# Rotating TensorE's loop over the recurrent rounds of a two-block model kernel

## The chip, the cores and the metric

One core of a Trainium2 chip runs the whole program. The metric is the device time of one execution in microseconds (us). The kernel before takes 2520.01 us, the median of three executions (2519.85 to 2521.83). A change of 0.2%, about 5 us, is about what a measurement of this kernel can tell from none.

## The reference

The first block of the model ends in a feed-forward part and begins with another; between them stands a mixer whose first branch is a recurrence over 512 tokens in 16 heads of 64 channels:

```python
def step(state, inp):
    r_t, w_t, k_t, v_t, a_t, b_t = inp
    sa = jnp.einsum('bhvk,bhk->bhv', state, a_t)
    state = (state * w_t[:, :, None, :] + sa[..., None] * b_t[:, :, None, :]
             + v_t[..., None] * k_t[:, :, None, :])
    return state, jnp.einsum('bhvk,bhk->bhv', state, r_t)
...
w = -jax.nn.softplus(-(w0 + jnp.tanh(wd) @ w2)) - 0.5
a = jax.nn.sigmoid(a0 + ad @ a2)
g = jax.nn.sigmoid(gd) @ g2
kk = kk / jnp.maximum(jnp.sqrt(jnp.sum(kk * kk, axis=-1, keepdims=True)), 1e-12)
...
y = ((wkv - mean) * lax.rsqrt(var + GN_EPS)).reshape(B, S, RWKV_WIDTH) * ln_w + ln_b
return (y + bonus.reshape(B, S, RWKV_WIDTH)) * g
```

The three products with `w2`, `a2` and `g2` are the low-rank products below, `kk` is the key divided by its length, and the last two lines are the closing normalization of a round. A second model of two layers follows the first block.

## The kernel before, in words

All weights come as one stream of 512 KB blocks of eight 128x128 tiles. SyncE loads a block into one of two RAW buffers, ScalarE rounds it to WHI (`round_block`, line 324, two halves), GpSimd writes the rest WLO = RAW - WHI (line 2795, two halves), and TensorE multiplies a tile in three matmuls of 512 columns: WHI by the high part of the input, WHI by the low part, WLO by the high part. `block_ready` (line 345) waits until both halves of WLO are written.

The recurrence is worked out in chunks of 64 tokens. A round takes two pairs of heads (p = 0 and 1), so there are four rounds; TensorE, ScalarE and VectorE each have a hardware loop over them (`Fori`, lines 982, 1212, 1320), and count semaphores tell each engine how far the others are. The order within a round is written out by hand, one list for each engine. Into TensorE's list are woven six streamed blocks (`streamed(0)` to `streamed(5)`) that project the inputs of the next round, and twelve blocks of another product (`modulation`).

The places that matter for the change:

- **End of a round.** TensorE finishes `streamed(5)` and then spreads the reciprocal deviations over a bank with `spread("varb", p)` (line 1056), eight small matmuls for each pair. VectorE follows with `n0_p`, `n1_p`, `n2_p` and `yf_p` (lines 1324 and 1332) for p = 0 and then p = 1. `n0_p` reads the bank that `varb` wrote.
- **Turn of the loop** at line 982, on TensorE.
- **Beginning of a round.** `low_ranks(p)` (lines 1036 to 1039) waits for `n0_p` of the round before, since it writes the bank that `n0_p` reads, and for the low-rank weights. Then `streamed(0)` (lines 1014 to 1016), then `kkss` (`token_sums`, line 1048), which waits for ScalarE's squares `kksq_p`; then `streamed(1)`, then the spread `kkb` (line 1056 again), which waits for VectorE's reciprocals `kkinv_p` (line 1336).
- **VectorE's list** from `n0_0` to `kkinv_0` has no choice of order: the closing normalization of two pairs, the modulation sums, six token shifts (lines 1324 and 1328), two scans (line 1391) with a difference each, then `kkmax` (line 1332) and `kkinv`.
- **ScalarE's list** begins a round with a wait for `yf_1`, then three activations of the low-rank results for each pair and `kksq_p`; `raw(q)` rounds the block after next when a streamed block is done and copies the result.

Of the kernel before, what the change touches and what calls it, by code (L numbers as in the profile page):

```python
# [30 lines left out]
P = 128  # L31
# [4 lines left out]
KT = D // P  # L36
# [10 lines left out]
PAIRS = RW_HEADS // 2  # L47
W_LORA, A_LORA, G_LORA = 64, 64, 160
# [198 lines left out]
def block_kernel(nc, xT, ctxT, vec, square, first, levels, trig, lora, wstream, outT):  # L247
    nblocks = wstream.shape[0]
    with ExitStack() as ctx:
        sem = lambda name: ctx.enter_context(nc.semaphore(name))  # L250

        class K:
            pe, act, dve = Counter(sem("tensor_steps")), Counter(sem("scalar_steps")), Counter(sem("vector_steps"))
# [8 lines left out]
        const_in, first_in, levels_in, lora_in, vec_in, ctx_in, trig_in, sin_in, out_done = (  # L262
            sem(n) for n in ("const_in", "first_in", "levels_in", "lora_in", "vec_in", "ctx_in", "trig_in", "sin_in", "out_done"))
        tensor_ready, vector_ready = sem("tensor_ready"), sem("vector_ready")
# [4 lines left out]
        def fixed(name, shape, dt=F32):  # L269
            t = nc.alloc_sbuf_tensor_at(name, shape, dt, offset=at[0])  # L270
            at[0] += -(-int(np.prod(shape[1:])) * 4 // 32) * 32
            return t
        X = fixed("X", [P, KT, T])
        RAW = fixed("RAW", [P, 2, UNITS * P])
        WHI = fixed("WHI", [P, 2, UNITS * P], F32R)
        WLO = fixed("WLO", [P, 2, UNITS * P], F32R)
# [31 lines left out]
        bank = [psum[i // 2][:, i % 2, :] for i in range(8)]  # L308
# [17 lines left out]
        def tile_of(t, slot, u, m=P):  # L326
            return t[:, slot, u * P:u * P + m]
# [16 lines left out]
        def block_ready(pe, q, i=0, nb=0):  # L344
            pe.wait_ge(split, 2 * (q + 1) + i * (2 * nb))
# [445 lines left out]
        LD = ra("LD", [P, 3, T])  # L791
        W3S = ra("W3S", [P, 2, 3 * P])
# [39 lines left out]
        SETS = [PairSet(p, ra) for p in range(2)]  # L832
# [7 lines left out]
        TWO = range(2)  # L840
        STREAMED, MODS, LOOP_BLOCKS = ROUND_ORDER.count("S"), ROUND_ORDER.count("M"), len(ROUND_ORDER)
        S_AT, M_AT = ([n for n, kind in enumerate(ROUND_ORDER) if kind == which] for which in "SM")
# [33 lines left out]
        def h_hi(t):  # L876
            return HHI[:, t, :]

        def h_lo(t):
            return HLO[:, t, :]  # L880
# [82 lines left out]
        def each_unit(pe, out, lhs, rhs):  # L963

            mm = None
            pe.sem_inc(tensor_ready)
            for n in range(CHUNKS):
                for h in range(2):
                    s = slice(h * HD, h * HD + HD)
                    mm = pe.matmul(out(s, n), lhs(s, n), rhs(s, n), start=True, stop=True)  # L970
            return mm

        def rwkv_tensor(pe, st):
            st.enter(pe, "pe")
            A, V, S = st.act, st.dve, st.pe
# [3 lines left out]
            unit = lambda t: lambda s, n: t[s, n * CHUNK:(n + 1) * CHUNK]  # L979
            wide = lambda lo, hi: lambda s, n: (lo if n < HALF else hi)[s, (n % HALF) * 2 * CHUNK:(n % HALF + 1) * 2 * CHUNK]  # L980
            mat = lambda t: lambda s, n: t[s, n, 0:CHUNK]
            with pe.Fori(0, PAIRS // 2) as i:
                def modulation(m):


                    half = m % 2
                    if half == 0:
                        if m:
                            turn(m // 2 - 1)
                        pe.wait_ge(*(A.at(f"row{m // 2 - 1}", i) if m else V.before("mods", i)))  # L990
                    block_ready(pe, st.b0 + M_AT[m], i, LOOP_BLOCKS)
                    slot, out = (st.b0 + M_AT[m]) % 2, bank[7][0:4, 0:ROW]
                    for u in range(KT // 2):
                        kt, cols = half * (KT // 2) + u, slice(u * ROW, (u + 1) * ROW)
                        pe.matmul(out, CHL[:, kt, :], WHI[:, slot, cols], start=kt == 0, stop=False)
                        mm = pe.matmul(out[0:2], CHL[:, kt, 0:2], WLO[:, slot, cols], start=False, stop=kt == KT - 1)
                        if u == KT // 2 - 1:
                            mm.then_inc(k.blocks_used, 1)
                        yield
                def turn(g):  # L1000
# [3 lines left out]
                        mm = pe.matmul(bank[7][:, ROW + 4 * (2 * g + n):ROW + 4 * (2 * g + n) + 4], ROWS[0:4, n * P:(n + 1) * P], eye[0:4, 0:4],  # L1004
                                       start=True, stop=True)
                    mm.then_inc(*S.inc(f"turn{g}"))
                def streamed(q):

                    b, out = S_AT[q], bank[5 if q in (1, 3) else 6]
                    pe.wait_ge(*(A.before("pb5", i), A.at("gg_1", i), A.at("pb0", i), A.at("pb1", i), A.at("pb2", i), A.at("pb4", i))[q])  # L1010
                    block_ready(pe, st.b0 + b, i, LOOP_BLOCKS)
                    slot, last = (st.b0 + b) % 2, KT - 1
                    for u in range(KT):
                        pe.matmul(out, tile_of(WHI, slot, u), h_hi(u), start=u == 0, stop=False)
                        pe.matmul(out, tile_of(WHI, slot, u), h_lo(u), start=False, stop=False)
                        mm = pe.matmul(out, tile_of(WLO, slot, u), h_hi(u), start=False, stop=u == last)
                        if u == last:
                            mm.then_inc(k.blocks_used, 1)
                        yield
                def whole(*blocks):  # L1020
                    for block in blocks:
                        for _ in block:
                            pass
# [2 lines left out]
                        next(block)  # L1026
                def unit_products(out, lhs, rhs, name):
                    each_unit(pe, out, lhs, rhs).then_inc(*S.inc(name))
                def low_ranks(p):

                    d = SETS[p]
                    pe.wait_ge(*V.before(f"n0_{p}", i))
                    if p == 0:
                        pe.wait_ge(lora_in, 16 + i * 16)
                    pe.sem_inc(tensor_ready)
                    pe.matmul(d.B[0], W3S[0:W_LORA, p, 0:P], LD[0:W_LORA, 0, :], start=True, stop=True).then_inc(*S.inc(f"zw_{p}"))
                    pe.matmul(d.B[1], W3S[W_LORA:P, p, 0:P], LD[W_LORA:P, 0, :], start=True, stop=True).then_inc(*S.inc(f"za_{p}"))
                    pe.matmul(d.B[2], W3S[:, p, P:2 * P], LD[:, 1, :], start=True, stop=False)
                    pe.matmul(d.B[2], W3S[:, p, 2 * P:3 * P], LD[:, 2, :], start=False, stop=True).then_inc(*S.inc(f"g_{p}"))
                def head_sums(name, p, out, src, *waits):  # L1040
                    for w in waits:
                        pe.wait_ge(*w)
                    pe.matmul(out, heads, src, start=True, stop=True).then_inc(*S.inc(f"{name}_{p}"))
# [6 lines left out]
                def spread(name, p, *waits):  # L1050
                    for w in waits:
                        pe.wait_ge(*w)
                    pe.sem_inc(tensor_ready)
                    for b in range(BLOCKS):
                        for h in range(2):
                            mm = pe.matmul(SETS[p].B[0][h * HD:(h + 1) * HD, b * P:(b + 1) * P],
                                           ROOT[:, p, 2 * b + h:2 * b + h + 1].to_broadcast([P, HD]), eye, start=True, stop=True)
                    mm.then_inc(*S.inc(f"{name}_{p}"))
# [80 lines left out]
                    mm.then_inc(*S.inc(f"o_{p}"))  # L1139


                low_ranks(0)
                low_ranks(1)
                whole(streamed(0))
                for p in TWO:
                    token_sums("kkss", p, SETS[p].E1, A.at(f"kksq_{p}", i))
                whole(streamed(1))
                for p in TWO:
                    spread("kkb", p, V.at(f"kkinv_{p}", i))
                whole(streamed(2))  # L1150
                head_sums("bonus", 0, SETS[0].B[1], SETS[0].RK[:, :], V.at("rk_0", i))
                whole(streamed(3))
# [51 lines left out]
                whole(tail)  # L1204
                for p in TWO:
                    spread("varb", p, V.at(f"rinv_{p}", i))

        def rwkv_scalar(act, st):
            A, V, S = st.act, st.dve, st.pe
# [396 lines left out]
        for u in range(NU):  # L1606
            b = u + 1
# [1189 lines left out]
        @block.tensor  # L2797
        def _(pe):
            ffn_tensor(pe, ffn1)
            pe.wait_ge(first_in, 16)  # L2800
            lora_tensor(pe, lora_st)
            rwkv_tensor(pe, pairs_st)
            attention_in_tensor(pe, att_in)
            attention_tensor(pe, att)
            merge_tensor(pe, merge)
            out_tensor(pe, ffn2)
            ffn_tensor(pe, ffn2)
            pe.wait_ge(trig_in, 16)
            for n, L in enumerate(layers):
                win_tensor(pe, L, layers[n - 1].out if n else ffn2.down)  # L2810
                small_tensor(pe, L)
                heads_tensor(pe, L)
                out2_tensor(pe, L)
            final_tensor(pe, final)
# [261 lines left out]
```

## Time and profile before

| what | value |
|---|---|
| time, median of three | 2520.01 us |
| the profiled execution | 2520.45 us, span 2518.7 us |
| TensorE matmul / weight load busy | 96% / 78% of the span |
| VectorE / ScalarE / GpSimd busy | 48% / 42% / 35% |
| mean granted TensorE clock | 0.990 of full speed |
| instruction fetches (queue q8) | 136 packets, 2.23 MB (16 KB each) |
| the four recurrent rounds | 431.74 us to about 951 us of the span |

Busy shares are means over the whole program. For this change only the stretches around the three turns of TensorE's loop count, near 559, 691 and 821 us, and the entry at 431.74 us. A line that ends in a number in square brackets gives the engine's idle time before the instruction and what the profile takes for its end.

### The profile page before, as it was taken

The numbers are of one execution on the slowest core, as the hardware profiler recorded it, in microseconds if no ns is written. First come the engines' busy times: TensorE is split into PE (matmuls) and PEld (weight loads), VectorE is DVE, ScalarE is ACT, GpSimd is POOL, SyncE is SP. The second block draws the span as 40 slices with busy tenths as digits, with TensorE's granted clock in tenths as the row PEclk, the third lists the DMA queues.
The fourth block names the chain that finished last, engine by engine and source line by source line (L and its number), as shares of the span: only waits on it lengthen the run. The fifth ranks groups of instructions, "written<-read, shape, count | busy, mean of one in ns | idle before, by whom it ended". The sixth has DMA issues, their size and how long they took to land.

```text
span 2518.7 us, 48369 instructions
## 1 busy us (share of the span) xinstructions
PE 2420.7 (96%) x18418; PEld 1975.4 (78%) x18418; DVE 1214.9 (48%) x2005; ACT 1066.9 (42%) x2160; POOL 889.4 (35%) x674
## 2 busy tenths in 40 slices
PE   8999999999999999999999999999999989998998
PEld 6888887878878787787887888888877668786776
DVE  3222225536363637555232223127668774777774
ACT  4233335434444444465343333233436652444662
POOL 3444554343424243223654444542321003333003
PEclk9999999999999999999999999999999999999999
DMA  4333333231313132212332323322110001222002
GB/s 147 94 98 99 101 104 95 66 95 58 94 58 103 58 95 75 67 44 71 107 135 84 100 92 100 102 83 66 59 50 26 2 1 51 66 70 73 10 2 76
DMA packets 52009, 187.45 MB, mean 74 GB/s; under 512 B 5760, under 2 KB 6016, under 8 KB 51712
## 3 DMA queue, kind: packets, MB, share of 16 engines
q1 hardware_dynamic: 50688, 180.69, 23.5%
q10 hardware_dynamic: 1152, 4.26, 0.5%
q8 instruction: 136, 2.23, 0.4%
q14 instruction: 33, 0.27, 0.0%
HBM read 182.83 MB, written 2.10 MB: 73 GB/s over the span
## 4 chain that ended last, share of the span: by engine, by line
issue 63%; POOL 23%; PE 10%; DVE 2%; POOLq 1%; ACT 1%; DMA 0%; SPq 0%; DVEq 0%; ACTq 0%
POOL WLO L2795 22%; PE psum L338 2%; PE psum L340 2%; PE psum L339 2%; PE psum L2528 1%; PE psum L2505 1%; PE psum L2543 1%; DVE MX L2615 1%; POOLq L2791 1%; PE psum L2511 1%; POOLq L2794 0%; ACT PX L2581 0%; DMA RAW<-in_wstream 0%; PE psum L2158 0%; DVE OUT L2739 0%
## 5 line engine op out<-in xcount | busy, mean ns | idle before, releaser
L2795 POOL TENSOR_TENSOR WLO<-RAW,WHI 128x512 fp32r<-128x512 f32 x664 | 883.5, 1353 | 1604.3 <-ACT WHI L324 1604.3
L324 ACT ACTIVATE WHI<-RAW 128x512 fp32r<-128x512 f32 x668 | 384.4, 623 | 992.8 <-PE psum L340 774.2
L338 PE MATMUL psum<-HHI,WHI 128*128 128x512 f32 x848 | 335.7, 396 | 17.3 <-POOL WLO L2790 9.6
L340 PE MATMUL psum<-HHI,WLO 128*128 128x512 f32 x848 | 331.6, 391 | 0.0
L339 PE MATMUL psum<-HLO,WHI 128*128 128x512 f32 x848 | 331.6, 391 | 0.0
L338 PEld LDWEIGHTS psum<-HHI,WHI 128*128 128x128 f32 x848 | 160.2, 189 | 53.0 <-POOL WLO L2790 9.6
L339 PEld LDWEIGHTS psum<-HLO,WHI 128*128 128x128 f32 x848 | 160.4, 189 | 34.2 <-issue 1.2
L340 PEld LDWEIGHTS psum<-HHI,WLO 128*128 128x128 f32 x848 | 160.1, 189 | 33.9
L2581 ACT ACTIVATE PX<-psum,NM 128x512 f32<-128x512 f32 (+1 forms) x216 | 121.0, 565 | 93.6 <-DVE NM L2618 80.3
L338 PE MATMUL psum<-H2XHI,WHI 128*128 128x512 f32 x336 | 138.8, 413 | 3.8 <-POOL WLO L2795 2.8
L338 PE MATMUL psum<-GHI,WHI 128*128 128x512 f32 x352 | 137.1, 390 | 0.0
L340 PE MATMUL psum<-GHI,WLO 128*128 128x512 f32 x352 | 137.0, 389 | 0.0
L339 PE MATMUL psum<-GLO,WHI 128*128 128x512 f32 x352 | 136.9, 389 | 0.0
L339 PE MATMUL psum<-H2XLO,WHI 128*128 128x512 f32 x336 | 132.4, 394 | 0.0
L340 PE MATMUL psum<-H2XHI,WLO 128*128 128x512 f32 x336 | 132.2, 393 | 0.0
L754 DVE TENSOR_TENSOR psum<-psum,FRSTD 128x512 f32<-128x512 f32 x44 | 30.7, 698 | 189.7 <-PE psum L340 189.6
L2615 DVE TENSOR_REDUCE MX<-psum 128x1 f32<-128x512 f32 (+1 forms) x216 | 107.8, 536 | 24.0 <-PE psum L2511 15.9
L2528 PE MATMUL psum<-SQC,PX 128*128 128x128 f32 x624 | 89.0, 280 | 21.4 <-ACT PX L2581 13.7
L2284 DVE SCALAR_TENSOR_TENSOR psum<-CIN,VEC,psum 128x783 f32<-128x783 f32 (+1 forms) x116 | 104.0, 897 | 3.9
L2528 PEld LDWEIGHTS psum<-SQC,PX 128*128 128x128 f32 x624 | 65.5, 141 | 43.3 <-issue 41.5
L778 DVE SCALAR_TENSOR_TENSOR X<-psum,X 128x512 f32 x16 | 11.1, 691 | 166.4 <-PE psum L340 166.4
L752 DVE TENSOR_TENSOR psum<-psum,FRSTD 128x512 f32<-128x512 f32 x44 | 30.7, 699 | 108.8 <-PE psum L340 102.2
(441 smaller groups left out, 5142.4 us busy)
## 6 DMA issues: line engine op xcount, KB each, us to landing
RAW<-in_wstream SPq DMA_DIRECT2D x333, 512.0 KB, 3.6
X<-in_xT SPq DMA_DIRECT2D x8, 256.0 KB, 6.0
W3S<-in_lora ACTq DMA_DIRECT2D x5, 384.0 KB, 3.2
out_T<-OUT SPq DMA_DIRECT2D x3, 512.0 KB, 2.7
XC<-in_ctxT ACTq DMA_DIRECT2D x1, 1024.0 KB, 5.0
TRIG<-in_trig ACTq DMA_DIRECT2D x1, 960.0 KB, 8.1
FCC<-in_first SPq DMA_DIRECT2D x1, 576.0 KB, 8.1
RAW<-in_wstream SPq DMA_DIRECT2D x2, 256.0 KB, 4.7
```

The costliest lines, as they stand in the source:

```text
L324: act.activation(WHI[:, q % 2, half], RAW[:, q % 2, half], ACT.Copy).then_inc(rounded, 1)
L338: pe.matmul(out, tile_of(WHI, slot, u), hi(kt), start=first and last[0], stop=False)
L339: pe.matmul(out, tile_of(WHI, slot, u), lo(kt), start=False, stop=False)
L340: mm = pe.matmul(out, tile_of(WLO, slot, u), hi(kt), start=False, stop=end and last[1])
L752: dve.tensor_tensor(gate, gate, FRSTD[:, :], ALU.mult).then_inc(*st.dve.inc(f"gate{n}"))
L754: dve.tensor_tensor(up, up, FRSTD[:, :], ALU.mult).then_inc(*st.dve.inc(f"up{n}"))
L2284: ins = dve.scalar_tensor_tensor(out=acc[i] if s < CONV_K - 1 else CACC[:, i, 0:span], in0=CIN[:, i, s:s + span], scalar=weight, in1=acc[i ...
L2505: pe.matmul(SCORES[a][:, at:at + w], QAM[:, i * 2 + a, qs], KAM[:, i * 2 + a, at:at + w], start=True, stop=True)\
L2528: mm = pe.transpose(TURNED[a][:, b * P:(b + 1) * P], PX[:, a, b * P:(b + 1) * P], eye)
L2581: act.activation(PX[:, a, c], SCORES[a][:, c], ACT.Exp, scale=scale_of(kind), bias=NM2[:, u % COLS:u % COLS + 1], accum_out=DEN2[:, cols]) ...
L2615: dve.tensor_reduce(MX2[:, cols], SCORES[a][:, c], AX, ALU.max).then_inc(*V.inc(f"mx{z}{u}"))
L2795: pool.tensor_tensor(WLO[:, s, half], RAW[:, s, half], WHI[:, s, half].bitcast(F32), ALU.subtract).then_inc(split, 1)
```

## The change

TensorE's loop is rotated. Its turn moves from the beginning of a round into the middle of `streamed(0)`: after four of that block's eight tiles. A new function `beginning` holds the low-rank products of both pairs and the first half of the block; it stands once ahead of the loop, with the half block first, and at the end of each round for the next one, with the half block last. The loop makes three passes instead of four, and the last round is written out behind it, without a next beginning. So the loop is turned twice where it was turned three times, and TensorE's program is longer by a round. The other engines' lists and loops stay as they are.

```diff
-            with pe.Fori(0, PAIRS // 2) as i:
+            AHEAD = KT // 2
+            def round_of(i, more):
...
-                def streamed(q):
+                def streamed(q, units=range(KT)):
...
-                    pe.wait_ge(*(A.before("pb5", i), A.at("gg_1", i), A.at("pb0", i), A.at("pb1", i), A.at("pb2", i), A.at("pb4", i))[q])
-                    block_ready(pe, st.b0 + b, i, LOOP_BLOCKS)
+                    if q:
+                        pe.wait_ge(*(A.at("gg_1", i), A.at("pb0", i), A.at("pb1", i), A.at("pb2", i), A.at("pb4", i))[q - 1])
+                        block_ready(pe, st.b0 + b, i, LOOP_BLOCKS)
...
-                low_ranks(0)
-                low_ranks(1)
-                whole(streamed(0))
+                whole(streamed(0, range(AHEAD, KT)))
...
+                if more:
+                    beginning(i, 1)
+
+            def beginning(i, ahead):
+
+                def half_block():
+                    b = ahead * LOOP_BLOCKS + S_AT[0]
+                    block_ready(pe, st.b0 + b, i, LOOP_BLOCKS)
+                    slot = (st.b0 + b) % 2
+                    for u in range(AHEAD):
+                        pe.matmul(bank[6], tile_of(WHI, slot, u), h_hi(u), start=u == 0, stop=False)
+                        pe.matmul(bank[6], tile_of(WHI, slot, u), h_lo(u), start=False, stop=False)
+                        pe.matmul(bank[6], tile_of(WLO, slot, u), h_hi(u), start=False, stop=False)
+                if not ahead:
+                    half_block()
+                for p in TWO:
+                    d = SETS[p]
+                    if ahead:
+                        pe.wait_ge(*V.at(f"n0_{p}", i))
+                    if p == 0:
+                        pe.wait_ge(lora_in, 16 + 16 * ahead + i * 16)
+                    pe.sem_inc(tensor_ready)
+                    pe.matmul(d.B[0], W3S[0:W_LORA, p, 0:P], LD[0:W_LORA, 0, :], start=True, stop=True).then_inc(*S.inc(f"zw_{p}"))
...
+                if ahead:
+                    pe.wait_ge(*A.at("pb5", i))
+                    half_block()
+            beginning(0, 0)
+            with pe.Fori(0, PAIRS // 2 - 1) as i:
+                round_of(i, True)
+            round_of(PAIRS // 2 - 1, False)
```

## Rows read from the trace of the kernel before

**Rows 1.** Timeline of TensorE, second round: start us, duration us, instruction [idle before].

```profile
557.33 1.97 PE L1056 MATMUL psum<-SQC,ROOT 128*64 128x128 f32 x32
562.20 1.19 PE L1036 MATMUL psum<-LD,W3S 64*128 64x512 f32 x1 [2.90 <-DVE DV L1324]
...
570.54 0.80 PE L1014 MATMUL psum<-HHI,WHI 128*128 128x512 f32 x1
571.17 0.40 PE L1015 MATMUL psum<-HLO,WHI 128*128 128x512 f32 x1
...
576.41 1.84 PE L1048 MATMUL psum<-SQC,E 128*128 128x2 f32 x16
...
583.75 1.97 PE L1056 MATMUL psum<-SQC,ROOT 128*64 128x128 f32 x32
```

**Rows 2.** Sequencer of TensorE, two loops' branches: ns min/median/max, first and last start.

```profile
L982 PEldq COMPARE_BRANCH  x4: 76/3392/3628, 558.2 to 950.1; - x4
...
L605 PEldq COMPARE_BRANCH  x20: 76/208/241, 56.7 to 1551.7; - x20
```

**Rows 3.** Timeline of TensorE, third and fourth rounds.

```profile
689.03 1.97 PE L1056 MATMUL psum<-SQC,ROOT 128*64 128x128 f32 x32
693.56 0.66 PE L1036 MATMUL psum<-LD,W3S 64*128 64x512 f32 x1 [2.56 <-DVE DV L1324]
...
713.87 1.97 PE L1056 MATMUL psum<-SQC,ROOT 128*64 128x128 f32 x32
...
819.10 1.97 PE L1056 MATMUL psum<-SQC,ROOT 128*64 128x128 f32 x32
...
844.10 1.97 PE L1056 MATMUL psum<-SQC,ROOT 128*64 128x128 f32 x32
```

**Rows 4.** Timeline of VectorE: third round's beginning, then two instructions of other rounds.

```profile
690.17 0.69 DVE L1324 TENSOR_TENSOR DV<-DV,psum 128x512 f32<-128x512 f32 x1 [3.37 <-PE psum L1056]
...
691.65 1.63 DVE L1324 TENSOR_TENSOR DV<-DV,BON 128x512 f32<-128x512 f32 x1
...
694.04 0.68 DVE L1324 TENSOR_TENSOR DV<-DV,psum 128x512 f32<-128x512 f32 x1
...
712.85 0.20 DVE L1336 RECIPROCAL ROOT<-ROOT 128x8 f32<-128x8 f32 x1
...
581.28 0.20 DVE L1336 RECIPROCAL ROOT<-ROOT 128x8 f32<-128x8 f32 x1
...
842.89 0.20 DVE L1336 RECIPROCAL ROOT<-ROOT 128x8 f32<-128x8 f32 x1
```

**Rows 5.** Sequencer of TensorE, lines 1046 and 1010, in windows of single rounds.

```profile
L1046 PEldq ALU_OP  x1: 32/32/32, 572.3 to 572.3; - x1
...
L1010 PEldq FUSED_REGOPS  x1: 43/43/43, 432.0 to 432.0; - x1
...
L1010 PEldq FUSED_REGOPS  x1: 42/42/42, 696.6 to 696.6; - x1
```

**Rows 6.** Timeline of ScalarE, third round: the two squares.

```profile
701.96 1.34 ACT L1216 ACTIVATE E<-RKV,VEC 128x512 f32<-128x512 f32 x2
```

**Rows 7.** Timeline of GpSimd: entry, then two blocks of the third round.

```profile
424.88 2.54 POOL L2795 TENSOR_TENSOR WLO<-RAW,WHI 128x512 fp32r<-128x512 f32 x2 [2.90 <-ACT WHI L324]
...
707.58 3.35 POOL L2795 TENSOR_TENSOR WLO<-RAW,WHI 128x512 fp32r<-128x512 f32 x2 [14.84 <-ACT WHI L324]
714.82 2.54 POOL L2795 TENSOR_TENSOR WLO<-RAW,WHI 128x512 fp32r<-128x512 f32 x2 [3.89 <-ACT WHI L324]
```

**Rows 8.** Busy us by stretch: length, PE, PEld, DVE, ACT, POOL, clock, DMA share, GB/s.

```profile
431.74:436.30 4.56, 4.56 (x8) 1.53 (x8) 4.08 (x6) 2.39 (x3) 1.56 (x1) 0.63 0.35 110
436.30:438.80 2.50, 2.50 (x9) 1.00 (x9) 2.35 (x4) 1.95 (x4) 0.00 (x0) 1.00 0.04 16
561.40:568.20 6.80, 6.00 (x10) 1.99 (x12) 5.61 (x13) 2.60 (x4) 0.00 (x0) 0.50 0.29 83
694.50:698.00 3.50, 3.50 (x6) 1.17 (x4) 2.63 (x9) 0.73 (x1) 0.00 (x0) 0.51 0.32 124
```

More of the change, by code:

```diff
@@ L1006, in turn @@
                     mm.then_inc(*S.inc(f"turn{g}"))
-                def streamed(q):
+                def streamed(q, units=range(KT)):
                     b, out = S_AT[q], bank[5 if q in (1, 3) else 6]
-                    pe.wait_ge(*(A.before("pb5", i), A.at("gg_1", i), A.at("pb0", i), A.at("pb1", i), A.at("pb2", i), A.at("pb4", i))[q])
-                    block_ready(pe, st.b0 + b, i, LOOP_BLOCKS)
+                    if q:
+                        pe.wait_ge(*(A.at("gg_1", i), A.at("pb0", i), A.at("pb1", i), A.at("pb2", i), A.at("pb4", i))[q - 1])
+                        block_ready(pe, st.b0 + b, i, LOOP_BLOCKS)
                     slot, last = (st.b0 + b) % 2, KT - 1
-                    for u in range(KT):
+                    for u in units:
                         pe.matmul(out, tile_of(WHI, slot, u), h_hi(u), start=u == 0, stop=False)
@@ L1028, in unit_products @@
                     each_unit(pe, out, lhs, rhs).then_inc(*S.inc(name))
[L1029 to L1039, printed above, removed]
                 def head_sums(name, p, out, src, *waits):
@@ L1206, in rwkv_tensor @@
                     spread("varb", p, V.at(f"rinv_{p}", i))
+                if more:
[19 more added lines that the diff above has]
+                    pe.matmul(d.B[0], W3S[0:W_LORA, p, 0:P], LD[0:W_LORA, 0, :], start=True, stop=True).then_inc(*S.inc(f"zw_{p}"))
+                    pe.matmul(d.B[1], W3S[W_LORA:P, p, 0:P], LD[W_LORA:P, 0, :], start=True, stop=True).then_inc(*S.inc(f"za_{p}"))
+                    pe.matmul(d.B[2], W3S[:, p, P:2 * P], LD[:, 1, :], start=True, stop=False)
+                    pe.matmul(d.B[2], W3S[:, p, 2 * P:3 * P], LD[:, 2, :], start=False, stop=True).then_inc(*S.inc(f"g_{p}"))
+                if ahead:
[5 more added lines that the diff above has]
+            round_of(PAIRS // 2 - 1, False)
         def rwkv_scalar(act, st):
```

## The prediction, as it was written before the result

> **What bounds the kernel now.** The page comes first: TensorE is busy 96% of the span at a clock of 0.990, so the program as a whole is TensorE's, and only a stretch in which TensorE stands still can give something back. Four such stretches touch the edit: the entry of the loop and its three turns. TensorE's timeline shows what a turn looks like: the last spread of a round runs from 557.33 for 1.97 us, then nothing until 562.20, 2.90 us of idle [rows 1]; the next turn shows 2.56 us [rows 3]. The timeline blames VectorE's `n0_0`. The reader should not take that over: in the third round `n0_0` starts at 690.17 and takes 0.69 us, so it is done at 690.86, before the spread itself ends at 691.00, and TensorE starts 2.7 us later [rows 3, 4]. The view of the sequencer's own instructions has the answer: the branch at line 982 takes 3.39 us in the median and 3.63 at most, and 76 ns in its shortest case, while the branch of the loop at line 605 takes 208 ns [rows 2]. So it is the branch back over a whole round that holds TensorE.
>
> The third view is VectorE's timeline at the same place. From `n0_0` at 690.17 to `kkinv_0`, which ends at 713.05, it runs 30 instructions one behind the other, with no idle over 0.31 us [rows 4]. TensorE's spread `kkb` needs `kkinv_0` and starts at 713.87 [rows 3]. Counted from V, the end of the `varb` spread (559.30, 691.00, 821.07), `kkb` starts at V+24.45, V+22.87 and V+23.03, and `kkinv_0` is done at V+22.18, V+22.05 and V+22.02 [rows 1, 3, 4]. This is what decides the case: TensorE loses its time at the turn, but VectorE's chain, which the edit doesn't touch, ends only 2.3, 0.8 and 1.0 us ahead of the place where TensorE needs it.
>
> **The change part by part.** The sum is made against the profiled execution, 2520.45 us (span 2518.7 us, 1.75 us around it), 0.44 above the median of the runs.
>
> *The branch.* It moves behind twelve matmuls of 512 columns, and one of three goes. How far the sequencer is ahead shows at line 1046: it gets there at 572.3, TensorE starts the instructions behind it at 576.41 [rows 1, 5]. At a pitch of 0.228 us ((576.41 - 571.17) / 23 [rows 1]) that is 18 matmuls. Behind the wait for `n0_1` stand 8 matmuls of the second low-rank set and the 12 of the half block, so the branch is reached when at most 18 are left. `n0_1` is done at 694.72, V+3.72 [rows 4]; the branch can begin by about V+5 and is back by V+8.4, and the half block lasts until V+9.45 (below). So I cost it at nothing, covered by those matmuls; without them it costs 3.4 us a turn.
>
> *After the branch.* The sequencer is held a second time: at line 1010, behind the two low-rank sets, it arrives 3.0 us after the turn's first matmul (696.6 against 693.56), in the first round, with no branch ahead, 0.3 us after it (432.0 against 431.74) [rows 3, 5, 8]. The loop's new top lies some 60 instructions further on, by count of the code. Whether a second hold still falls into the first matmuls is open: nothing, or, if it ends 3.3 us after the branch as now (696.6 against a branch back at 693.3), V+11.7 - V+9.45 = 2.25 us in the middle of the block. I take nothing, as a fetch brings 16 KB and the new top would be in the next one. The Trainium skill (Runtime: NRT & Kernel Launch, Instruction fetch mechanics) has the sequencer stream the following blocks by itself, so that crossing a block's boundary is mostly hidden. By that rule the second hold costs nothing at all; the rows above disagree with it for the block after a taken branch, and with them the sum could be 2.25 us a turn higher on TensorE's path.
>
> *TensorE's path after the turn.* The first low-rank set can start at V+0.1. In the first round a set took 4.56 us at a granted clock of 0.63 and 2.50 at 1.00 [rows 8]; with no idle ahead I take 2.50: V+2.6. The second set waits for `n0_1`: V+3.8 to V+6.3. Queued behind that wait are the half block and the branch; nobody else waits for them. The half block takes 0.63 us for the first matmul (571.17 - 570.54 [rows 1]) and 11 x 0.228, to V+9.45; its waits are covered, since block 0's WLO is written a block ahead and `pb5` is copied before. The second half ends at V+12.2. `kkss` needs ScalarE's squares, whose list starts only after `yf_1`; the first of the two is done at 701.96 + 0.67, V+11.6 [rows 6], just in time. From `kkss` to `kkb` it is 583.75 - 576.41 = 7.34 us [rows 1]: TensorE is ready for `kkb` at V+19.5.
>
> *Where the stall goes.* `kkinv_0` is late next. With its times as they are, and 0.1 for the wait, `kkb` starts at V+22.3, 22.15 and 22.1: gains of 2.15, 0.72 and 0.93, 3.8 us in all. That is the upper bound. But the WLO of the block after next now comes earlier. It starts 0.95 us after TensorE is through `streamed(1)` (714.82 against 713.87), for 2.54 us [rows 3, 7], so it would lie at V+20.45 to V+23.0, on VectorE's last difference, `kkmax` and `kkinv_0`. Where GpSimd writes WLO, VectorE's operations grow: `n2_0` takes 1.63 us where the like `n0_0` takes 0.69 [rows 4]. One such hit is 0.9 us, two are 1.8. With one the gain is 3.8 - 2.7 = 1.1 us, with two it is -1.6. I take one, since the chain is nearly through when the first half arrives.
>
> *The clock.* TensorE then stands idle from V+19.5 to about V+23, 2.6 to 3.9 us, ahead of `kkb`. At the old turns the granted clock fell to 0.50, the lower level of 1.2 GHz, over 6.8 us at the turn with 2.90 us of idle and over 3.5 us at the one with 2.56 [rows 1, 3, 8]. There the slow matmuls stood ahead of the wait for VectorE, and much of their price was hidden. Behind `kkb` nothing hides it: TensorE runs the next blocks without idle. The price of a fall is at most 4.56 - 2.50 = 2.06 us [rows 8]; at least 1.3, half of what is left of 3.4 us if it begins 0.8 before the work does, as at 561.40 against 562.20 [rows 1, 8]. I take 1.5 for each of three turns, 4.5 us (3.9 to 6.2).
>
> *The entry.* Block 0's WLO is written by 427.42 [rows 7], so TensorE starts at 431.74 as before, with the half block ahead of the low-rank sets. Some 3.4 of the first 4.56 us were at 1.2 GHz [rows 8]. At twice 0.228 seven and a half matmuls pass in that time, the others take 1.0 us, then 2 x 2.50 for the sets and 3.14 for the second half: `kkss` at 444.3. Before it came 576.41 - 570.54 = 5.87 us after 438.80, at 444.67 [rows 1, 8]. That is -0.3 us (nothing to -0.4).
>
> *The longer program* runs straight, its last round ahead of the same code as before: nothing; the untaken branch is 76 ns [rows 2].
>
> **Sum.** 2520.45 - 0.3 - 1.1 + 4.5 = 2523.55; against the median some 2523.1. I forecast 2523 us: no change that can be told.
>
> **The rivals.**
>
> - *The idle moves, the clock stays up.* As above without the falls: 2520.45 - 0.3 - 1.1 = 2519.05, with bounds of 2516.3 (no hit) and 2521.7 (two). For it: if TensorE arrives later at `kkb`, the idle is shorter than any that a fall followed here. Against it: 2.6 us and more is as long as at the old turns.
> - *The gain arrives in full.* VectorE's chain would have to end by V+19.4, 2.7 us sooner than in any of three turns. Then `kkb` starts at V+19.5: -4.95 - 3.37 - 3.53 - 0.3, 2508.3 us. Nothing in the rows shortens the chain; about 1.9 us of the third round's is GpSimd's hits from 707.58 on [rows 7], and they don't vanish by coming earlier, as VectorE has no idle to take them.
> - *Slower: the block's WLO pushes `kkinv_0` back.* Two hits make `kkb` start at V+24, the idle over 4 us, every fall at its full price: 2520.45 - 0.3 + 1.6 + 6.2 = 2527.9. It decides from the point at which the first half of WLO begins before `kkmax` is through (V+21.8); at V+20.45 it does.
> - *The second hold remains.* 2.25 us of idle in the middle of the block in two turns: TensorE is ready for `kkb` at V+21.75, with a fall of the clock there at about V+23.5. With 0.9 won at the first turn, 0.7 lost at the second, and the last turn, without a branch, as forecast (1.5 lost): 2520.45 - 0.3 + 1.3 = 2521.5.
>
> **How the numbers follow.** Forecast 0.45, clock stays up 0.25, slower 0.12, second hold 0.10, full gain 0.08. Below 2515 lie the full gain and a hundredth of the second case: faster 0.09. Above 2525 lie the slower case and about a quarter of the forecast, whose bounds go to 2528: slower 0.24. No change 0.67. The range of 2515.5 to 2527 leaves out the full gain and the upper end of the slower case. The forecast's own range is 2520 to 2528.
>
> **What would show it.** The branch at line 982 still takes about 3.4 us, twice, with no idle behind it; the first low-rank set starts within 0.2 us of the spread's end; the second still waits for `n0_1`; an idle of 2.6 to 3.9 us ahead of `kkb`, ended by VectorE's reciprocal, and a granted clock of 0.50 behind it. VectorE's time from `n0_0` to `kkinv_0` would be 22.9 us (690.17 to 713.05) or up to two hits longer. The prediction is wrong if that chain gets shorter, if TensorE idles inside `streamed(0)`, or if no fall follows the idle.

## The result, and the profile after

The changed kernel takes 2528.88 us (median of 8 executions, 2525.51 to 2531.12) where the kernel before took 2519.93 (8 executions, 2517.78 to 2522.09): a ratio of 1.0035, with a 95% interval of 1.0026 to 1.0044. That is slower by some 9 us, more than a measurement of this kernel can mistake for nothing, and above the range of the prediction. The profiled execution has a span of 2526.5 us, 7.8 us longer than before. From the head of its page (busy us, share of the span, instructions; then packets, MB and share of the queue that fetches instructions):

```profile
PE 2419.1 (96%) x18418; PEld 1977.5 (78%) x18418; DVE 1221.1 (48%) x2005; ACT 1066.6 (42%) x2160; POOL 893.7 (35%) x674
...
q8 instruction: 131, 2.15, 0.3%
```

The page tells nothing of the loss; the stretches around the turns do. TensorE's timeline of the second round, the answer to [rows 1] (the spread of `varb` and of `kkb` is now line 1047, `kkss` line 1039, the low-rank sets begin at line 1218, the half block is lines 1206 to 1208), and two lines of the third and fourth rounds:

```profile
556.68 1.97 PE L1047 MATMUL psum<-SQC,ROOT 128*64 128x128 f32 x32
558.84 0.66 PE L1218 MATMUL psum<-LD,W3S 64*128 64x512 f32 x1 [0.19 <-issue]
...
562.53 0.66 PE L1218 MATMUL psum<-LD,W3S 64*128 64x512 f32 x1 [0.65 <-DVE DV L1346]
...
565.01 0.79 PE L1206 MATMUL psum<-HHI,WHI 128*128 128x512 f32 x1
...
570.91 1.84 PE L1039 MATMUL psum<-SQC,E 128*128 128x2 f32 x16
...
582.95 0.66 PE L1047 MATMUL psum<-SQC,ROOT 128*64 128x128 f32 x3 [4.63 <-DVE ROOT L1354]
...
715.83 1.08 PE L1047 MATMUL psum<-SQC,ROOT 128*64 128x128 f32 x7 [4.62 <-DVE ROOT L1354]
...
848.82 1.09 PE L1047 MATMUL psum<-SQC,ROOT 128*64 128x128 f32 x8 [4.60 <-DVE ROOT L1354]
```

The turn's idle is gone: 0.19 us behind the spread, 0.65 us ahead of the second set. The idle stands ahead of `kkb` instead, 4.6 us in each of the rounds 2 to 4. The branch is as long as it was [rows 2], but nothing waits for it:

```profile
L1226 PEldq COMPARE_BRANCH  x3: 83/3287/3349, 563.7 to 829.6; - x3
```

The view by windows shows the idle of the second round, then the spread `kkb` of the three rounds (length, busy us of TensorE, weight loads, VectorE, ScalarE and GpSimd, then the granted clock, the DMA share and GB/s):

```profile
578.31:582.95 4.64, 0.01 (x2) 0.03 (x1) 4.54 (x7) 4.46 (x8) 3.35 (x2) 0.97 0.03 13
582.95:586.10 3.15, 3.15 (x30) 3.15 (x32) 1.18 (x3) 0.13 (x1) 0.00 (x0) 0.51 0.45 166
715.83:719.20 3.37, 3.37 (x32) 3.29 (x32) 1.40 (x3) 0.15 (x1) 0.00 (x0) 0.50 0.47 156
848.82:852.40 3.58, 3.58 (x33) 3.26 (x33) 1.52 (x3) 0.16 (x1) 0.00 (x0) 0.52 0.43 151
```

While TensorE stands, VectorE is busy for 4.54 of 4.64 us: it is the engine that is late. Behind the idle the granted clock is 0.50 to 0.52, the lower of its two levels (1.2 GHz), so the spread takes 3.5 to 3.6 us where it took 1.97. What VectorE and GpSimd do in that time, from their timelines:

```profile
579.83 1.57 DVE L1346 TENSOR_TENSOR SG<-CSUM,SG 128x512 f32<-128x512 f32 x1
581.33 1.23 DVE L1354 TENSOR_SCALAR ROOT<-ROOT 128x8 f32<-128x8 f32 x1
582.60 0.20 DVE L1358 RECIPROCAL ROOT<-ROOT 128x8 f32<-128x8 f32 x1
582.72 0.17 DVE L1354 TENSOR_SCALAR ROOT<-ROOT 128x8 f32<-128x8 f32 x1
```

```profile
571.96 3.76 POOL L2817 TENSOR_TENSOR WLO<-RAW,WHI 128x512 fp32r<-128x512 f32 x2 [11.55 <-ACT WHI L324]
579.19 3.35 POOL L2817 TENSOR_TENSOR WLO<-RAW,WHI 128x512 fp32r<-128x512 f32 x2 [3.47 <-ACT WHI L324]
```

GpSimd's second WLO job (579.19 to 582.54) covers the last difference, 1.57 us where the like one takes 0.69, and `kkmax`, 1.23 us where the next `kkmax` takes 0.17. Both halves hit. The first of the two jobs was on the chain before, too (577.46 in the second round, 707.58 in the third [rows 7]); the second stood behind `kkb` (714.82 [rows 7]) and has now moved ahead of it. `kkinv_0` ends 24.15 us behind V, the end of the spread of `varb`, instead of 22.1.

One more idle is new. In the last round, which is now written out behind the loop, TensorE stops in the short products of the state steps, and the profile names nothing that it waits for ("issue"):

```profile
938.01 0.27 PE L1110 MATMUL psum<-VTOK,KTOK 64*64 64x64 f32 x2 [1.46 <-issue]
```

The idle begins at 936.56. In the microsecond before, the view of DMAs for the window from 935.5 to 936.0 has one packet of instructions (packets, MB, share):

```profile
q8 instruction: 1, 0.02, 11.5%
```

By rounds, all from TensorE's timelines: the rounds end at 959.31 us where they ended at 951.27, 8.04 us later. The first V is 0.66 us earlier. `kkb` stands at V+24.30, 24.28 and 24.27, against 24.45, 22.87 and 23.03: -0.15, +1.41, +1.24, or 2.5 us lost. From `kkb` to the next V it is 108.60, 108.72 and 110.49 us against 107.25, 107.2 and 107.2 [rows 1, 3]: 6.2 us lost. The rest of the program gives 0.24 back.

### The profile page after: what moved, and what is told of

Read it like the earlier page. It is cut to its first block, busy times and chain, and to the rows that moved or that the text cites. A ratio compares the mean times of both kernels' runs of the same rounds, so it can differ in the third digit from the quotient of the medians.

```text
span 2526.5 us, 48278 instructions
## 1 busy us (share of the span) xinstructions
PE 2419.1 (96%) x18418; PEld 1977.5 (78%) x18418; DVE 1221.1 (48%) x2005; ACT 1066.6 (42%) x2160; POOL 893.7 (35%) x674
## 4 chain that ended last, share of the span: by engine, by line
issue 63%; POOL 23%; PE 10%; DVE 2%; POOLq 1%; ACT 1%; DMA 0%; SPq 0%; DVEq 0%; ACTq 0%
POOL WLO L2817 22%; PE psum L338 2%; PE psum L340 2%; PE psum L339 2%; PE psum L2550 1%; PE psum L2527 1%; PE psum L2565 1%; DVE MX L2637 1%; POOLq L2813 1%; PE psum L2533 1%; POOLq L2816 0%; ACT PX L2603 0%; DMA RAW<-in_wstream 0%; PE psum L2180 0%; DVE OUT L2761 0%
```

## The experiments

The theory after the result had two parts, (1) two more hits of GpSimd on VectorE's chain make `kkb` late, and (2) the idle ahead of `kkb` lowers the clock behind it; the first experiment brought a third, (3) straight code is held, apart from the rotation. The rival to (1) was that VectorE's chain is late by itself, to (2) that the lower clock is free, to (3) that the last idle belongs to the rotation. In the table, V and `kkb` are read from TensorE's timeline of each kernel; the last column is the longest idle that only straight rounds have.

| kernel | us, median | ratio (95%) | `kkb` behind V, rounds 2, 3, 4 | `kkb` to next V | held |
|---|---|---|---|---|---|
| before | | | 24.45, 22.87, 23.03 | 107.25, 107.2, 107.2 | none |
| changed | 2528.88 | 1.0035 (1.0026 to 1.0044) | 24.30, 24.28, 24.27 | 108.60, 108.72, 110.49 | 1.46 |
| e1_straight | 2538.94 | 1.0076 (1.0062 to 1.0090) | 24.27, 24.27, 24.25 | 113.72, 110.88, 112.62 | 1.81, 1.13, 2.26 |
| e2_straight_fill | 2527.22 | 1.0028 (1.0019 to 1.0037) | 24.30, 24.28, 24.27 | 108.28, 108.52, 108.32 | 2.51, 1.03, 1.36, 1.14 |
| e3_late_round | 2520.19 | 0.9995 (0.9986 to 1.0004) | 22.32, 22.32, 22.30 | 108.78, 108.48, 107.90 | 0.57 |
| e4_early6 | 2511.46 | 0.9962 (0.9948 to 0.9976) | 24.34, 24.32, 24.31 | 103.32, 103.32, 106.47 | 1.44 |
| e5_fill | 2527.72 | 1.0034 (1.0021 to 1.0046) | 24.32, 24.28, 24.28 | 107.15, 107.41, 108.02 | 0.54 |
| e6_early4_late | 2509.53 | 0.9959 (0.9945 to 0.9972) | 22.34, 22.32, 22.30 | 104.39, 104.42, 105.22 | 0.58 |
| e7_before_early4 | 2520.39 | 0.9999 (0.9990 to 1.0008) | 27.17, 26.26, 27.47 | 104.45, 104.43, 104.63 | none |
| e8_last_out | 2524.19 | 1.0015 (1.0006 to 1.0025) | 22.96, 24.70, 24.27 | 107.45, 107.15, 110.59 | 1.72 |

Ratios are to the kernel before on the same chip: median 2520.16 us beside e1 to e4 and 2520.06 beside e5 to e8.

### e1_straight: no branch at all

```diff
-            with pe.Fori(0, PAIRS // 2) as i:
+            for i in range(PAIRS // 2):
```

> The kernel before with TensorE's four rounds written out and no loop, so no branch at all; otherwise its old order (both low-rank sets, then all of streamed(0)). Theory: VectorE's chain from n0_0 to kkinv_0 decides, and GpSimd's WLO stretches it when TensorE comes early. Then TensorE is ready for the kkb spread 19.7 us after V in rounds 2 to 4, as in the changed kernel, waits until about V+24.2, and the clock falls to 1.2 GHz behind it: 2526 to 2530 us, like the changed kernel, though every branch is gone. Rival: the program's layout and the branch decide (the changed kernel lost by instruction fetches in its longer program); then the 3.4 us of each of three branches come back: 2508 to 2515 us.

Measured: 2538.94 us, slower than either theory allowed. The turn's idle is gone here too, and `kkb` comes at V+24.27, as in the changed kernel, although nothing is rotated: the lateness belongs to TensorE's being early, not to the rotation. What neither theory held is in TensorE's timeline, here of the rounds 2, 3 and 4, in the middle of the state steps:

```profile
674.78 0.21 PE L1138 MATMUL psum<-QS,SS 64*64 64x64 f32 x1 [1.81 <-issue]
...
812.90 0.21 PE L1135 MATMUL psum<-MA,ZS 64*64 64x64 f32 x1 [1.13 <-issue]
...
948.13 0.21 PE L1138 MATMUL psum<-QS,SS 64*64 64x64 f32 x1 [2.26 <-issue]
```

Three holds, 5.2 us, and behind two of them the granted clock falls again, to 0.55 in the windows behind them (behind the one of 1.13 us it stays at 1.00):

```profile
674.78:682.30 7.52, 7.52 (x101) 6.41 (x102) 0.00 (x0) 1.75 (x3) 1.56 (x2) 0.55 0.23 72
948.13:951.95 3.82, 3.81 (x64) 3.70 (x64) 0.00 (x0) 0.30 (x1) 0.19 (x1) 0.55 0.43 144
```

So the hold of the changed kernel's last round is no single case, and part (3) was formed on this run.

### e2_straight_fill: the same, with the idle ahead of kkb filled

```diff
                 whole(streamed(1))
+                if not (isinstance(i, int) and i == 0):
+                    pe.wait_ge(*A.at("pb0", i))
+                    for _ in range(4):
+                        pe.matmul(bank[6], heads, FCC[:, FC["scan"]:FC["scan"] + T], start=True, stop=True)
                 for p in TWO:
                     spread("kkb", p, V.at(f"kkinv_{p}", i))
```

> The straight kernel, with four more fp32 matmuls of 512 columns in rounds 2 to 4 (constants into the bank that streamed(2) starts afresh; their result is used by nobody) between streamed(1) and the wait for the kkb spread. Each takes about 0.9 us, 3.6 of the 4.6 us of idle. Theory: the idle is only filled, so kkb starts at the same V+24.2, but the clock stays at 2.4 GHz and the spread takes 1.97 us, not 3.5: 1.4 us a round, 4.2 us less than the straight kernel. Rival: the fall costs nothing that another engine doesn't hide: no difference from the straight kernel, or more time by the added matmuls.

Measured: 11.7 us less than e1_straight, where 4.2 were expected. The clock stays at 1.00 behind `kkb` and, this time, behind the holds as well:

```profile
584.13:587.50 3.37, 3.37 (x38) 2.96 (x39) 2.14 (x4) 0.11 (x1) 0.00 (x0) 1.00 0.49 160
540.78:544.20 3.42, 3.42 (x67) 2.91 (x68) 0.00 (x0) 0.60 (x1) 0.00 (x0) 1.00 0.48 161
```

`kkb` is not earlier by 0.1 us (V+24.27 to 24.30), so everything won lies behind it: from `kkb` to the next V 12.1 us are saved in three rounds, of which 1.7 are shorter holds (5.2 against 3.5 us in the rounds 2 to 4) and 10.4 are five falls of the clock that don't come, some 2.1 us each. The expectation had counted the three behind `kkb` alone. In each of these rounds, what is left over the kernel before (1.03, 1.3 and 1.1 us) is the hold (1.03, 1.36, 1.14). Round 1, which has no filler, is the same code in both kernels; it was held for 2.51 us here and not at all in e1_straight.

### e3_late_round: GpSimd's job held back

GpSimd's job on the block after next starts when ScalarE has rounded that block; in ScalarE's list the rounding is moved behind the next five activations.

```diff
                 def raw(q):
                     block_out(act, st.b0 + S_AT[q], i, LOOP_BLOCKS)
-                    after(S_AT[q])
+                    if q != 1:
+                        after(S_AT[q])
...
+                after(S_AT[1])
                 since_before(0)
                 raw(2)
```

> The changed kernel with one step of ScalarE's list moved: the rounding of the block after streamed(1) (and with it GpSimd's WLO of that block) comes behind the two am1 activations, so that it no longer meets VectorE's last difference and kkmax. Theory: those two operations return from about 1.57 and 1.23 us to 0.69 and 0.17, kkinv_0 is done at V+22.2 and kkb starts 2 us earlier in rounds 2 to 4: 5.7 us less, 2523 us with the falls of the clock still there (an idle of 2.6 us), 2519 us if they go too. Rival: VectorE's chain is long for another reason: no difference from 2528.9 us.

Measured: 8.7 us less than the changed kernel. TensorE's timeline and, beside it, VectorE's and GpSimd's:

```profile
580.08 1.34 PE L1047 MATMUL psum<-SQC,ROOT 128*64 128x128 f32 x16 [2.65 <-DVE ROOT L1356]
```

```profile
578.92 0.69 DVE L1348 TENSOR_TENSOR SG<-CSUM,SG 128x512 f32<-128x512 f32 x1
579.53 0.16 DVE L1356 TENSOR_SCALAR ROOT<-ROOT 128x8 f32<-128x8 f32 x1
```

```profile
571.07 3.75 POOL L2819 TENSOR_TENSOR WLO<-RAW,WHI 128x512 fp32r<-128x512 f32 x2 [11.55 <-ACT WHI L324]
582.08 2.96 POOL L2819 TENSOR_TENSOR WLO<-RAW,WHI 128x512 fp32r<-128x512 f32 x2 [7.26 <-ACT WHI L324]
```

The second job starts at 582.08, behind `kkb`; the difference and `kkmax` are back at 0.69 and 0.16 us, and `kkb` comes at V+22.3 instead of 24.3 in all three rounds: the two hits cost 2.0 us a round, 6 us in the kernel. The idle is 2.65 us, what the prediction had without a hit. The other 2.7 us are a fall that doesn't come and a shorter hold. The windows of the three spreads:

```profile
580.08:583.12 3.04, 3.04 (x33) 2.71 (x33) 1.71 (x3) 2.96 (x5) 1.04 (x1) 0.62 0.02 5
711.18:714.46 3.28, 3.28 (x33) 3.11 (x33) 1.31 (x3) 2.96 (x5) 1.28 (x2) 0.58 0.00 0
841.96:843.93 1.97, 1.97 (x33) 1.80 (x33) 0.89 (x3) 1.97 (x4) 0.00 (x0) 1.00 0.03 8
```

After idles of 2.65, 2.66 and 2.64 us the clock falls twice and stays up once.

### e4_early6: the idle filled with the kernel's own work

```diff
                 whole(streamed(1))
+                third = streamed(2)
+                some(third, 6)
                 for p in TWO:
                     spread("kkb", p, V.at(f"kkinv_{p}", i))
-                whole(streamed(2))
+                whole(third)
```

> The changed kernel with the first six of streamed(2)'s eight tiles moved ahead of the kkb spread, on TensorE alone. They take 6 x 3 x 0.228 = 4.1 us and fill the idle of 4.6 us with work that is needed anyway. Theory: kkb starts at V+24.2 as now, with no fall of the clock, and 4.1 + 1.45 us a round come back in rounds 2 to 4: 16.6 us less, about 2512 us. Rival: what follows kkb waits for VectorE as well (bonus_0 for rk_0), so that the work moved ahead only opens a new idle behind it: at most the 4.4 us of the falls, 2524 us or more.

Measured: 2511.46 us, as expected, 17.4 less than the changed kernel and 0.38% under the kernel before. `kkb` is not a bit earlier (V+24.3, 0.6 us of idle left), but six tiles of the next block are done by then, and no fall follows; from `kkb` to the next V it is 103.32 us, 3.9 less than before, about what six tiles take (18 matmuls at a pitch of 0.228 us, 4.1 us). The last round has the hold of 1.44 us again, and a fall behind it (granted clock 0.50 from 923.86 to 927.27), 3.15 us together.

### e5_fill: filler in the changed kernel

The edit of e2_straight_fill in the changed kernel. There the round's number is a register within the loop, so the fillers stand in round 1 as well, where TensorE has no idle.

> The changed kernel as it is, with four filler products (fp32, written to a bank that is free, their result unused) in the idle before the kkb spread of rounds 2 to 4; no work of the kernel is moved. In the changed kernel TensorE stands 4.60 to 4.64 us there, the granted clock is 0.5 for 3.4 us behind it, and the way from kkb to the end of the round is longer by 1.35, 1.53 and about 1.5 us. Theory (the lower clock behind the idle is a part of the loss, beside the idle itself): the clock stays at 1.0 behind kkb, the spread takes 1.97 us instead of 3.5, kkb itself starts when it did (24.3 us after the end of the varb spread), and the time falls by about 4.4 us, to 2524.5, a ratio of 1.0018 to the kernel before. Rival (only VectorE's lateness counts; what follows kkb waits for other engines anyway): the clock stays up and the time stays at 2528.9, 1.0035.

Measured: 2527.72 us, by the time alone the rival. The trace tells it apart. The clock stays at 1.00 behind `kkb` (window from 585.70 to 589.00 us), and from `kkb` to the next V it is 107.15, 107.41 and 108.02 us instead of 108.60, 108.72 and 110.49: 5.2 us won, of which 0.9 is a shorter hold, so the three falls cost 4.3 us. But the fillers take 3.6 us, and in round 1 nothing hides them: `kkb` of that round comes at 453.74 instead of 451.50, and the first V 2.7 us later (561.38 against 558.64). It would be more, but at the entry of the rounds the granted clock stayed at 1.00 in this execution (431.41 to 435.00 us), where it was 0.68 in the changed kernel's (431.08 to 435.00). At the end of the rounds 2.5 us are left of the gain (956.84 against 959.31), and the rest of the program took 1.4 us longer in this execution. So the price of the falls is shown by the trace, and not by the time.

### e6_early4_late: both cures

The edits of e3_late_round and e4_early6 together, with 4 tiles instead of 6.

> The changed kernel with both cures at once: ScalarE's release of GpSimd's WLO job is held until behind its next activations, as in e3_late_round, and the first 4 of the 16 tiles of streamed(2) are put ahead of the kkb spread. In e3_late_round kkb starts 22.3 us after the end of the varb spread and TensorE stands 2.65 us for it, which is what 4 tiles of 0.655 us fill. Theory (VectorE's chain of 22.3 us and the idle are the whole of it): no idle over 0.1 us ahead of kkb, no lower clock behind it, a period of 22.3 + 107.25 - 2.6 = 127.0 us instead of 132.9 in the changed kernel and 130.1 in the kernel before; with an instruction fetch and a lower clock of some 3 us in the straight last round, as in e4_early6, the time is 2509 to 2510 (0.996). Rival (WLO's half block, pushed behind kkb, hits VectorE there on work that decides): a period no shorter than the 127.65 of e4_early6, and 2511.5 or more.

Measured: 2509.53 us, the fastest of all, 0.41% under the kernel before. TensorE comes to `kkb` without an idle of 0.1 us; the window before the spread of round 2, and the spread with what follows it:

```profile
577.20:579.77 2.57, 2.57 (x12) 1.85 (x11) 2.47 (x7) 1.67 (x4) 0.00 (x0) 1.00 0.12 46
579.77:583.20 3.43, 3.43 (x40) 3.00 (x40) 2.20 (x4) 2.97 (x5) 1.42 (x1) 1.00 0.02 5
```

V follows V in 126.7 us in the rounds 2 and 3; 127.0 were expected, 132.9 stand in the changed kernel. The job pushed behind `kkb` hits nothing that decides.

### e7_before_early4: the order without the rotation

The edit of e4_early6 with 4 tiles, in the kernel before.

> The kernel before, not rotated, with the first 4 tiles of streamed(2) ahead of the kkb spread; nothing else changed. There TensorE comes to kkb without an idle, so nothing is to be filled. Theory (the order is worth something only where the rotation has made TensorE early): kkb 2.6 us later in each round, the rest of streamed(2) 2.6 us shorter, the end of each round where it was; 2520, within 2 us of the kernel before. Rival 1 (the order alone is the gain seen in e4_early6, whatever the turn): 2509 to 2512. Rival 2 (what VectorE does behind kkb decides the round in this kernel): up to 2.6 us later in each of four rounds, 2530.

Measured: 0.9999. `kkb` comes 2.7 to 4.4 us later and the next V 2.5 to 2.8 us sooner behind it. The new order gives nothing where TensorE isn't early, and the rotation without it loses 0.35%. The two together give 0.4%.

### e8_last_out: only the last round outside the loop

```diff
-            with pe.Fori(0, PAIRS // 2) as i:
+            def one_round(i):
...
+            with pe.Fori(0, PAIRS // 2 - 1) as i:
+                one_round(i)
+            one_round(PAIRS // 2 - 1)
```

> One part of the change alone: the kernel before with its loop over three rounds and the fourth round written out straight behind it; not rotated, the branch of 3.4 us still stands before the second and third rounds. Theory (straight code is not free: the instruction fetch holds TensorE in the dense short products of the state steps, by 1.46 us in the last round of the changed kernel and by 1.1 to 2.5 us in seven rounds of the two straight kernels, with the clock sometimes lower behind it): rounds 2 and 3 as before; round 4 begins without the turn's idle of 2.7 us, so kkb waits for VectorE (4.6 us idle, lower clock behind it, 24.3 us after the spread), and a hold of 1 to 2.3 us stands near the end of the round; together 2522 to 2526 (1.001 to 1.0025). Rival (the longer program costs nothing, as the prediction took it): no hold in the last round; kkb where it was, a lower clock of 1.5 us behind it at most, 2520 to 2521.5 (1.000 to 1.0006).

Measured: 2524.19 us, within the theory's bounds. In the straight round, from TensorE's timeline:

```profile
846.25 1.12 PE L1056 MATMUL psum<-SQC,ROOT 128*64 128x128 f32 x8 [4.63 <-DVE ROOT L1335]
...
935.54 0.27 PE L1119 MATMUL psum<-VTOK,KTOK 64*64 64x64 f32 x2 [1.72 <-issue]
```

That is the whole last round of the changed kernel, without a rotation: the idle of 4.63 us, the lower clock behind it (0.51 from 846.25 to 849.60), and a hold at the same products. The round takes 134.9 us from V to V, 4.7 more than before (130.2); in the changed kernel 134.8. So the hold belongs to the straight code.

## Why the prediction was wrong

**What held.** The branch behind the half block costs nothing: in the second round it begins at V+5.05 (563.7) and takes 3.35 us, to V+8.4, as forecast. No idle of TensorE inside `streamed(0)` shows a second hold. TensorE is ready for `kkb` at V+19.67, forecast V+19.5. VectorE's chain ends the idle, as forecast. The fall of the clock behind `kkb` comes at each of the three, and costs 4.3 us (changed kernel against e5_fill); 4.5 were in the sum. The 3.0 us that the prediction read as a second hold in the kernel before were so only in part: line 1010 stands behind the wait for `n0_1`, done at 694.72 [rows 4], so at the turn that it was read from at most 1.9 us before 696.6 [rows 5] are left for it.

**What came out by luck.** The entry was to give 0.3 us, and the first V is 0.66 us earlier, but not by the new order. TensorE's first matmul of the rounds, in the changed kernel and in the kernel before:

```profile
431.08 0.47 PE L1206 MATMUL psum<-HHI,WHI 128*128 128x512 f32 x1 [1.85 <-issue]
```

```profile
431.74 1.19 PE L1036 MATMUL psum<-LD,W3S 64*128 64x512 f32 x1 [2.25 <-issue]
```

It comes 0.66 us earlier, 0.40 of it by a shorter idle that the prediction didn't have; from there to the first V it is 127.57 us against 127.56.

**What failed: "Where the stall goes".** The step took one hit of GpSimd, 0.9 us a round, "since the chain is nearly through when the first half arrives". The job was placed rightly, to within 0.1 us: V+20.54 (579.19), forecast V+20.45. But the chain still had the difference, `kkmax` and `kkinv_0` ahead of it, and the job stretched the first two: by 0.88 us the difference, by 1.06 `kkmax`, which is 128x8 in size. Two hits, 2.0 us a round by e3_late_round. The trace of the kernel before had this price. In its second round the first job meets the same two operations, here on GpSimd and on VectorE:

```profile
577.46 3.75 POOL L2795 TENSOR_TENSOR WLO<-RAW,WHI 128x512 fp32r<-128x512 f32 x2 [16.41 <-ACT WHI L324]
```

```profile
578.48 1.59 DVE L1324 TENSOR_TENSOR SG<-CSUM,SG 128x512 f32<-128x512 f32 x1
579.99 1.25 DVE L1332 TENSOR_SCALAR ROOT<-ROOT 128x8 f32<-128x8 f32 x1
```

They grow by 0.90 and 1.08 us, and the prediction's own reading of the third round, 1.9 us from 707.58 on, is two hits of one job as well. So the 1.1 us of gain in the sum became 2.5 us of loss, 3.6 us of the error. The rival that names this mechanism had it as -1.6 and, with falls at their full price, 2527.9 us; its point of decision (the first half begins before V+21.8) was met by the prediction's own numbers, and yet it was given 0.12.

**What failed beside it: "The longer program".** Straight code was priced at nothing, and it held the last round for 1.46 us; e8_last_out shows the hold without the rotation. The two together, 3.6 + 1.5 = 5.1 us, are the larger part of what lies between the forecast of 2523 and the 2528.9 measured; the other 0.8 us are within what executions scatter.

**Why the change loses at all.** It removes an idle of 2.6 to 2.9 us at three turns, but TensorE meets VectorE again 20 us later. Before, it came there 0.8 to 2.3 us after `kkinv_0` was done [rows 1, 3, 4], and stood for nothing; now it stands there 4.6 us, and pays for the clock in full. The rotation is a gain only with something to do there: 10 us in e6_early4_late against the kernel before.

## What to carry to other kernels

Before a stall is taken off one engine, add up the other engine's chain to the next place where the two meet: no more than the distance between them can be won, and the idle that moves there can bring a lower clock along. Work that is triggered by the engine made faster comes earlier too; lay it on the other engine's list instruction by instruction, and count a small one as full. Then put independent work into the idle's new place: here the rotation alone cost 0.35%, the new order alone gave nothing, and both, with the trigger held back, gave 0.41%.

## What the runs showed of the hardware

**Straight code was held more than loops.** In the state steps and just ahead of them 13 of 14 straight rounds were held for 0.54 to 2.51 us; none of the 26 rounds in loops was, by 0.3 us or more. It is a stretch of short products: in the microsecond before 11 of the 13 holds TensorE took some 40 to 60 matmuls and weight loads. In each of the 13 an instruction packet had started 2.2 to 2.9 us before the hold ended, so a fetch that comes too late is the likely cause, but no run changed the fetches alone. Why the loops' fetches, of the same 16 KB, come in time was not tried and stays open: the 26 rounds are passes of only eight loops, so it may also be a matter of where the blocks begin in the code. The same code of TensorE was held for 1.46 us in the changed kernel and for 0.57 in e3_late_round. The number of fetches is not the reason, as e1_straight has 126 instruction packets in the whole program and the kernel before 136. The Trainium skill (Runtime: NRT & Kernel Launch, Instruction fetch mechanics) has the crossing of a block's boundary in straight code as mostly hidden and gives the price of branches as a reason for full unrolling where possible. With the first the count agrees: of 16 instruction packets in the changed kernel's last round (824.55 to 959.31 us) one went with a hold. What the same section of the Trainium skill says of a taken branch, that it waits for a fetch when its target lies outside the pages at hand, agrees with the 3.29 and 3.35 us of the branch here. As for the unrolling, the unrolled kernel was 0.76% or 19 us slower, but only 5.2 us of that are the holds themselves; most of the rest are the later `kkb` (2.4 us) and five falls of the clock (10.4 us), three of them behind `kkb`.

**The length of an idle didn't decide over the clock.** After 2.65 us it fell and after 2.64 it didn't (e3_late_round); after a hold of 1.81 us it fell (e1_straight), after one of 2.51 us it didn't (e2_straight_fill). After each of the seven idles of 4.6 us it did. At the entry of the rounds seven kernels have the same idle of 1.85 us: the clock fell behind it in the changed kernel, e1_straight and e4_early6 and stayed up in e2_straight_fill, e3_late_round, e5_fill and e6_early4_late. The windows behind it of the changed kernel and of e3_late_round:

```profile
431.08:435.00 3.92, 3.92 (x12) 2.88 (x12) 3.44 (x4) 0.00 (x0) 1.99 (x2) 0.68 0.20 56
```

```profile
431.72:435.00 3.28, 3.28 (x14) 2.45 (x16) 2.82 (x3) 0.00 (x0) 2.00 (x2) 1.00 0.10 10
```

**Beside GpSimd a tiny VectorE operation waits like a large one.** `kkmax`, 8 elements a partition, took 1.23 us beside a WLO job and 0.17 alone; a difference of 512 elements a partition took 1.57 against 0.69. `kkmax` ended at 582.56, the job at 582.54.
